# A hybrid decoder layer: projection matmuls, turned outputs and block scores at other tiles of an attention head

## The edit

Three tables say how many projection matmuls follow each tile's score (a key is the tile, a value the number). The tables, the tiles at which outputs are turned, the tile and the bank of the block scores, and the tiles at which ScalarE and VectorE come to them are changed. Each table still adds up to 16. No operation is added or removed.

```diff
--- before.py
+++ after.py
@@ -126,9 +126,12 @@
 PV_AT.update({ui: [ui - 4] for ui in range(24, 40)})
 PV_AT.update({22: [16, 17], 23: [18, 19]})
 
-SIDE_0 = {ui: 2 if ui % 2 == 0 and ui < 10 else 1 for ui in range(11)}
-SIDE_1 = {ui: 3 if ui in (16, 17) else 2 if ui == 23 else 1 for ui in range(13, 24)}
-SIDE_2 = {ui: 2 if ui < 38 else 1 for ui in range(31, 40)}
+SIDE_0 = {0: 3, 1: 3, 2: 3, 3: 2, 4: 1, 5: 1, 6: 1, 7: 2}
+SIDE_1 = {ui: 2 if ui in (16, 17, 24) else 1 for ui in range(10, 25) if ui not in (20, 22)}
+SIDE_2 = {ui: 2 if ui in (36, 37, 38) else 1 for ui in range(27, 40)}
+assert all(sum(side.values()) == 16 for side in (SIDE_0, SIDE_1, SIDE_2))
+
+TURN_1, TURN_0, BLOCKS = 8, 20, 28
 
 WARM = 48
 
@@ -707,13 +710,13 @@
                     spread((3,), *early, 0, SIDE_0, ui)
                     spread((3,), *early, 1, SIDE_1, ui)
                     spread((3,), *late, 0, SIDE_2, ui)
-                    if ui == 28 and nxt < 8:
-                        block_scores((3,), nxt)
+                    if ui == BLOCKS and nxt < 8:
+                        block_scores(SCORES, nxt)
                     for done in PV_AT.get(ui, ()):
                         pv(hd, done)
-                    if ui == 11 and hd >= 1:
+                    if ui == TURN_1 and hd >= 1:
                         turn_out(SCORES, hd - 1, 1)
-                    if ui == 25:
+                    if ui == TURN_0:
                         turn_out(SCORES, hd, 0)
                 for n in range(LAG):
                     proj(SCORES, *late, 1, range(4 * n, 4 * n + 4))
@@ -899,12 +902,12 @@
                     e.wait_ge(pe_att, "s", hd, ui)
                     h.activation(out=pT[k % NP][:, 0:w], in_=PS[banks.of("s", hd, ui)][:, 0:w], func=AF.Exp, scale=SCALE_A).then_inc(
                         act_exp.handle, act_exp.up(hd, ui))
-                    if ui == 10 and nxt < 8:
+                    if ui == 7 and nxt < 8:
                         if nxt == 1:
                             for half in range(2):
                                 e.wait_ge(st_v[1][half], 7)
                         q_in(nxt)
-                    if ui == 10 and nxt == 8:
+                    if ui == 7 and nxt == 8:
                         qc_in(0)
                 if nxt == 8:
                     break
@@ -1217,18 +1220,18 @@
                 nxt = hd + 1
                 for ui in range(NU):
                     seen(hd, ui)
-                    if ui == 11 and hd >= 1:
+                    if ui == TURN_1 - 2 and hd >= 1:
                         gate_out(hd - 1, 1)
-                    if ui == 15:
+                    if ui == 14:
                         divide(hd, 0)
-                    if ui == 24 and nxt < 8:
+                    if ui == 23 and nxt < 8:
                         q_in(nxt)
-                    if ui == 24 and nxt == 8:
+                    if ui == 23 and nxt == 8:
                         qc_in(0)
-                    if ui == 26:
+                    if ui == TURN_0 - 2:
                         gate_out(hd, 0)
                     if nxt < 8:
-                        if ui == 29:
+                        if ui == BLOCKS - 2:
                             past_scores(nxt)
                         elif ui == 38:
                             three_best(nxt)
```

## The program it belongs to

```python
s_blk = jnp.einsum('bhqd,bhnd->bhqn', qc, k_mean)
s_blk = jnp.where(blk_ids < blk, s_blk, -jnp.inf)
_, sel = lax.top_k(s_blk, n_sel)
...
p = jax.nn.softmax(logits.astype(jnp.float32), axis=-1).astype(v.dtype)
...
return (jnp.einsum('bhqrk,bhqrkd->bhqd', p_sel, v_sel)
        + jnp.einsum('bhqk,bhkd->bhqd', p_own, v_own))
...
y_a = _moba_attention(q_a, k_a, v_a) * jax.nn.silu(z_a)
```

## The kernel as it stood

| | |
|---|---|
| median of 3 runs | 1679.72 us (1678.07 to 2009.21) |
| the profiled execution's own time | 1675.97 us |
| its span, slowest core | 1674.4 us (all cores 1670.1 to 1674.4) |
| TensorE busy | 1637.4 us (98%) |
| VectorE, ScalarE, GpSimd busy | 624.2, 405.3, 115.0 us |
| attention heads | from 572 us to about 975 us of the span |
| TensorE on the chain that ended last | 92% |

### One profiled run, no edit

How to read it: one execution, slowest core, us unless ns; L and a number is a source line. 1 busy time by engine, 2 the same in 40 slices (tenths; PEclk the granted TensorE clock), 3 DMA queues, 4 the chain that set the end, 5 groups by cost and what they waited for, 6 DMA issues and landing times.

```text
span 1674.4 us, 24663 instructions; the slowest of 8 cores (1670.1 to 1674.4 us)
## 1 busy us (share of the span) xinstructions
PE 1637.4 (98%) x9096; PEld 829.6 (50%) x9096; DVE 624.2 (37%) x1205; ACT 405.3 (24%) x692; POOL 115.0 (7%) x221
## 2 busy tenths in 40 slices
PE   8999999999999999999999999999999999999997
PEld 4444555555555455555555544444444444444443
DVE  3882122111112345655555354411311312212587
ACT  2210100010101455666665422411011011011000
POOL 3100000000000000000000100001111110110000
PEclk9999999999999999999999999999999999999999
DMA  9987255444473866666765362457566575442931
GB/s 138 187 167 135 68 102 84 87 91 89 91 138 70 180 132 140 133 134 151 160 145 110 56 96 51 70 81 115 87 97 105 78 123 82 76 71 55 253 143 76
DMA packets 75363, 186.21 MB, mean 111 GB/s; under 512 B 9328, under 2 KB 38768, under 8 KB 69360
## 3 DMA queue, kind: packets, MB, share of 16 engines
q0 software_dynamic: 31248, 110.18, 41.9%
q1 hardware_dynamic: 44000, 74.46, 15.5%
HBM read 269.09 MB, written 25.69 MB: 176 GB/s over the span
## 4 chain that ended last, share of the span: by engine, by line
PE 92%; DMA 4%; DVE 1%; ACT 1%; issue 1%; POOL 0%; DVEq 0%; ACTq 0%; POOLq 0%
PE ps L579 39%; PE ps L783 10%; PE ps L634 10%; PE ps L619 7%; PE ps L793 7%; PE ps L659 3%; PE ps L681 3%; PE ps L563 3%; PE ps L555 3%; DMA R_P<-wmv 3%; PE ps L627 1%; PE ps L545 1%; PE ps L537 1%; DMA R_MG<-wBvg 1%; ACT R_P L900 1%
## 5 line engine op out<-in xcount | busy, mean ns | idle before, releaser
L579 PE MATMUL ps<-R_XT,R_P 128*128 128x512 bf16 x3072 | 717.1, 379 | 5.8 <-DVE R_P L1062 5.2
L579 PEld LDWEIGHTS ps<-R_XT,R_P 128*128 128x128 bf16 x3072 | 297.3, 98 | 327.4 <-issue 8.0
L900 ACT ACTIVATE R_P<-ps 128x512 bf16<-128x512 f32 (+2 forms) x320 | 165.5, 559 | 52.7 <-PE ps L659 48.1
L783 PE MATMUL ps<-R_Y,R_P 128*128 128x512 bf16 x768 | 168.4, 379 | 0.0
L634 PE MATMUL ps<-R_MG,R_P 128*128 128x512 bf16 x768 | 168.1, 379 | 0.0
L619 PE MATMUL ps<-R_P,R_Y 128*128 128x384 bf16 x1024 | 167.7, 326 | 0.0
L938 ACT ACTIVATE R_P<-ps 128x512 f32<-128x512 f32 x96 | 57.3, 597 | 418.4 <-PE ps L579 418.4
L1182 DVE TENSOR_TENSOR R_P<-R_P 128x512 bf16<-128x512 bf16 (+2 forms) x336 | 117.8, 372 | 68.2 <-ACT R_P L900 64.8
L1283 DVE TENSOR_TENSOR rden<-ps,R_P 128x512 f32<-128x512 f32 x32 | 22.1, 692 | 320.7 <-PE ps L783 320.5
L619 PEld LDWEIGHTS ps<-R_P,R_Y 128*128 128x128 bf16 x1024 | 100.2, 98 | 67.1
L659 PE MATMUL ps<-R_P,R_MG 128*128 128x512 bf16 (+3 forms) x432 | 114.3, 308 | 10.6 <-DVE R_Y L1204 6.5
(11 more groups left out here) (126 smaller groups left out, 1087.1 us busy)
## 6 DMA issues: line engine op xcount, KB each, us to landing
R_P<-wA POOLq DMA_DIRECT2D x96, 512.0 KB, 5.6
R_P<-xc POOLq DMA_DIRECT2D x8, 1536.0 KB, 14.8
R_P<-wbr POOLq DMA_DIRECT2D x48, 256.0 KB, 5.3
R_MG<-v_scr SPq DMA_DIRECT2D x8, 1056.0 KB, 20.6
R_MG<-kT_scr SPq DMA_DIRECT2D x8, 1024.0 KB, 22.4
v_scr<-R_P SPq DMA_DIRECT2D x16, 396.0 KB, 4.6
kT_scr<-R_P SPq DMA_DIRECT2D x8, 768.0 KB, 4.3
R_Y<-wA POOLq DMA_DIRECT2D x8, 512.0 KB, 17.8
```

Source lines behind the costliest of these rows:

```text
L579: i = h.matmul(PS[bank_of[name]][:, :], lhsT=ws[sl][:, kc, :], rhs=xT[:, kc, half * 512:(half + 1) * 512], start=kc == 0, stop=kc == 15)
L783: i = h.matmul(PS[b][:, :], lhsT=wbr_sb[fc % 2][br][:, kc, :], rhs=Y[:, br * 8 + kc, half * 512:(half + 1) * 512], start=kc == 0, stop=kc ...
L900: h.activation(out=pT[k % NP][:, 0:w], in_=PS[banks.of("s", hd, ui)][:, 0:w], func=AF.Exp, scale=SCALE_A).then_inc(act_exp.handle, act_exp ...
```

## Timing with the edit

New time over old: 0.9884, so faster.

The kernel with the change takes 1659.43 us (median of 5 runs, 1656.85 to 1660.87) against 1678.3 us before: a ratio of 0.9884, 95% interval 0.9871 to 0.9897. That is 18.9 us less, past the lower end of the predicted range. In some executions of any of these kernels the cores of a die run at a lower granted clock and take longer (2009.21 us once before), and the ratios leave such executions out. The slowest core of the profiled execution has a span of 1658.9 us, its own time is 1660.48 us.

What follows compares the result with a forecast made beforehand. TensorE was taken to bound the attention stage, its waits for PSUM banks being the whole prize: 15.8 us less 2.5 us for new waits gives 13.3 us, so 1679.7 - 13.3 = 1666.4 us, range 1661.5 to 1674.5.

Steps and rivals of the forecast that it cites:

- TensorE's waits for banks are the whole prize: Attention stage: TensorE's matmuls follow without a gap except when waiting for a PSUM bank, 15.8 us over eight heads.
- The sum, 15.8 us of waits less 2.5 us for new ones, 13.3 us in all: Attention stage, eight heads: waits of 6.5 (gating), 5.2 (block scores) and 4.1 us (exponentials) go, less 2.5 us left.
- The second term, 2.5 us for new short waits: Over eight heads: short waits at tiles 8 to 12, and masks held up behind VectorE's early wait, allowed 2.5 us.
- The forecast of 1666.4 us: Whole kernel: 1679.7 us before less 13.3 us of TensorE's waits, none given back later; range 1661.5 to 1674.5 us.
- the start of the sum: Whole kernel: the time before the change, 1679.7 us, from which the prediction took 13.3 us.
- the wait for the first exponential goes: Head's start, fifth score: five more projection matmuls ahead of it, 1.1 us, cover its wait of 0.58 us.
- the waits for the gating go because VectorE stands ready two tiles ahead: Turned outputs: the bank comes free one or two tiles sooner, so both gating waits nearly go; 6.5 us over eight heads.
- the third projection no longer waits for the reading of the block scores: Block scores leave bank 3, so this projection's wait goes; waits behind their reading are 5.2 us over eight heads.
- The way to a slower kernel: Attention heads: VectorE, waiting for transposes, delays masks; value products lose 17 us, giving 1684 us; over 2% slower: 1%.

## Afterwards

### Why the prediction was wrong in its size

The main cause of the measured outcome: TensorE next to never waits inside an attention head any more. Four waits a head are gone, the same 353 matmuls take 45.25 us instead of 47.98 us, and from the first score to the end one core, core 2, is 20.8 us faster (20.4 us in the mean of the cores, 18.9 us in the timed median, 1678.3 to 1659.4 us).

- **That TensorE's waits for banks are the whole prize: right.** After the change that core has one wait of 0.6 us left in the stage, an old one, and no matmul became faster: 48 projection matmuls in a row take 10.36 us before and after, and busy time fell only by what had been drawn over the waits.
- **The sum, 15.8 us of waits less 2.5 us for new ones, 13.3 us in all: this step failed, in both terms.** The first was too small. The profile draws a matmul of 512 columns for 0.38 us though the next can start after 0.22 us, so each wait hides its first 0.16 us under the matmul ahead of it. Thirty waits went: 16.0 us drawn and 4.8 us hidden make 20.8 us. Three comparisons bear the price out: 2.73 us less a head for 2.13 us drawn; with the first table, the turned outputs and the block scores moved but nothing else, 0.90 us more a head than with all, where 0.32 and 0.31 us are drawn; and 0.10 us a head lost with no wait drawn at all when VectorE was made to come late in the changed kernel. The second term, 2.5 us for new short waits, was too large: all that came up in the head that was read is 0.05 us, about 0.4 us over the stage. With those three parts together two such waits did come up, 0.9 us a head, but the diff's other parts remove them: the even second and third table, with ScalarE's copy of q that goes with them, are worth 0.48 us a head, VectorE's division and copy of q one tile earlier 0.42 us. The prediction priced the first table and passed over the rest.
- **The forecast of 1666.4 us** missed by 7.0 us. The gain, 18.9 us instead of 13.3 us, accounts for 5.6 us of it; the other 1.4 us are the start of the sum, 1679.7 us in three runs then and 1678.3 us in five now. Cores that came to their first score 1.65 us later in the mean hid a part of the miss, which was luck.
- **That the wait for the first exponential goes: right,** and eleven projections ahead of the fifth score were enough. Alone this brought 0.53 us a head and not 0.74, because TensorE then stood 0.22 us longer at the next wait.
- **That the waits for the gating go because VectorE stands ready two tiles ahead: half right.** In the kernel before, with TensorE's order untouched, the earlier visits alone took these two waits away, and the one for the block scores too, but made a new one of 0.78 us, and brought 1.03 of the 2.73 us. In the changed kernel they are hardly needed: put back late, they cost 0.10 us a head. The rest of the change, the new tiles for the transposes and block scores and the moved projections, leaves VectorE about enough time by itself; which part of it does so was not tried.
- **That the third projection no longer waits for the reading of the block scores, since these leave its bank: right.** It never waits in the changed kernel, not even with VectorE's visits late. But moved alone, with the reading three tiles earlier, the block scores met a bank that the gating still held, waited 1.08 us there, and a head won 0.48 us.
- **The way to a slower kernel, VectorE holding up the masks until value products wait 0.7 us three times a head: it came up only in small.** With the first table, the turned outputs and the block scores moved and nothing else, one value product a head waited 0.32 us as drawn; with the whole change one waits 0.05 us. VectorE stands 18.4 us for transposes and 2.9 us for block scores, but it has that time to spare, since it is busy for about 25.6 us of a head's 45.25.

The parts do not add up alone: 0.53, 0.58 and 0.48 us a head, 1.83 us together, 2.73 us with the tables and the earlier copies and division. Each taken by itself lets TensorE come sooner to the next reader that is late, which takes back a part of the gain.

### What to carry to other kernels

Price a wait of the engine that bounds the stage by the distance between starts, not by the idle time drawn: add to each wait the part by which a matmul is drawn longer than the step to the next one (0.16 us here), and look for waits too short to be drawn. Where several readers free banks late in one loop, one fix alone brought only half to three quarters of what it removed (0.58 of 1.12 us, 0.53 of 0.74 us a head), so read the whole diff for what it does against the wait that comes next. Either the reader's visit can be moved ahead, or the order of the waiting engine changed so that it asks for the bank later; with the second done here, the first brought only 0.10 us a head more.

### What the runs showed of the hardware

The busy time of TensorE is not a measure of its work: with the same 353 matmuls a head it was 45.87 us before and 45.30 us after, in stretches of 48.00 and 45.30 us. The Trainium skill, Perfetto Trace Analysis, section "Identifying the Most-Contended Engine", says that the busy share of matmuls is not a good measure of how close a kernel is to the roofline, because pipelined matmuls look smaller in a trace. The traces agree that it is no good measure, with 98% of the span busy on the page before and 98% after, and 1.2% of the time gained between them (the page after lacks 153 of the 9096 matmul records). As to the reason, this profile shows the other way round: a matmul of 512 columns is drawn for 0.38 us, and the next starts 0.216 us after it.

The granted clock was 1.00 (2.4 GHz) in the stretches of both kernels that are shown above, so the gain is no matter of the clock.
